# First weight tile of each token-phase projection in token form, with half of its low parts subtracted on GpSimd

## The chip, the cores and the metric

The kernel runs on one core of one Trainium2 chip. The metric is the device time of one execution in microseconds (us), the median of several runs. All numbers of the trace come from one profiled execution.

## The reference, cut to what matters

A two-layer block on 256 tokens of width 1024 is followed by a second block that holds, for these tokens, four SwiGLU feed-forwards, a short convolution and a windowed attention. The change lies in the second block's work on the tokens.

```python
def rmsnorm(x, g):
    xf = x.astype(jnp.float32)
    y = xf * lax.rsqrt(jnp.mean(xf * xf, axis=-1, keepdims=True) + RMS_EPS)
    return (y * g.astype(jnp.float32)).astype(x.dtype)

def adaln_in(x, g, shift, scale):
    return rmsnorm(x, g) * (1 + scale) + shift

def adaln_out(x, y, g, gate, weight):
    return x + weight * gate * rmsnorm(y, g)

def swiglu(h, w_gu, w_down):
    gu = h @ w_gu
    return (jax.nn.silu(gu[..., :D_FF]) * gu[..., D_FF:]) @ w_down

# of second_block, per layer i, for the tokens x
        x = ffn_sublayer(x, mx, 0, g[0], g[1], ffn_w_gu[i, 0], ffn_w_down[i, 0])
        hx = adaln_in(x, g[2], mx[3], mx[4])
        if use_attn:
            yx, yz = window_attention_mixer(hx, hz, attn_w_qkv[j], attn_w_o[j], attn_sink[j],
                                            cos, sin, not last)
        else:
            yx = short_conv_mixer(hx, conv_w_in[j], conv_w[j], conv_w_out[j])
        x = adaln_out(x, yx, g[3], mx[5], 1.0)
        x = ffn_sublayer(x, mx, 6, g[4], g[5], ffn_w_gu[i, 1], ffn_w_down[i, 1])
```

## The kernel before

The last 1,000 us of the kernel are the *token phase*: feed-forward x00, the convolution, feed-forwards x01 and x10, the attention, feed-forward x11, in this order. Each is a projection that reads normalised features (`hT`: 8 chunks of 128 features by 256 tokens, as a rounded part `hT_hi` and a rest `hT_lo`), some work of its own, and a projection back to the token form `x_tok` (two tiles of 128 tokens by 1024 features).

**Weights.** A weight tile is 1024 features by 512 columns. SyncE loads it into `raw`; it is then split in four *quarters* of two chunks each. ScalarE rounds a quarter (`split_hi`, L337: `w_hi`), VectorE subtracts (`split_lo`, L350: `w_lo` = `raw` - `w_hi`). There is one slot for each of the four quarters, so quarter k of the next tile can be rounded only after TensorE has finished with quarter k of this one (`used`). A product of one chunk is three matmuls: rounded by rounded, rounded by rest, rest by rounded.

**Forms of a product.** In *feature form* the weights stay in the array and the tokens move: `project_features` (three matmuls of 256 columns for each of 8 chunks and 4 blocks, 96 in a tile) and `project_wide` (L798 and L801: one matmul of 512 columns and one of 256 for the same, 64 in a tile). In *token form* the tokens stay and 512 weight columns move: per tile 8 chunks, 2 token tiles and 3 matmuls, 48 in all. The convolution uses the first, the feed-forwards' gate and up projection (11 tiles) the second, queries and keys (`project_tokens`) the third. In x00 alone, which takes over from the expert layer of the first block, tile 0 is in token form already: `first_tokens` makes token tile 0's half while the experts still run, `second_tokens` the other half, and the result is turned into feature form by transposes (`turn_hidden`, L2768) in the middle of tile 1.

**The entry.** Between one projection's end and the next one's start stands `token_norm`, five times (convolution, x01, x10, queries and keys, x11). In order: the sums of squares of the last output give 1/root (L2978, L2966, L2983); VectorE makes the gate column (L2840) and the scale column (L2915), and adds the scaled output to both tiles of `x_tok` (L2985, two instructions); ScalarE squares each tile and takes the root (L2892, L2894); VectorE normalises tile 0 in one instruction and tile 1 in two (L2925); TensorE broadcasts the gate row (L1094), transposes 16 blocks (L2867), and runs filler matmuls in between (`keep_busy`, L1034); ScalarE copies the gate row (L2898) and applies scale and shift to 8 chunks of 256 tokens (L2904), in five pieces (chunks 0, 1, 2-3, 4-5, 6-7); VectorE makes `hT_hi` and `hT_lo` of each piece (L2931, L2932), after which TensorE may use those chunks (`arrive`). ScalarE rounds the first three quarters of the next projection's first tile before the entry (`HI_EARLY` = 3) and the fourth in it; VectorE subtracts two quarters before the entry (`LO_EARLY` = 2), and the other two at its end, behind all features. Each engine works through its own instructions in the order written.

## Time and profile before

| | us |
|---|---|
| median of 3 runs | 3519.25 |
| lowest and highest of the 3 | 3514.08, 3525.2 |
| the profiled execution's own time | 3510.96 |
| its span, first to last instruction | 3509.2 |
| the token phase in it, from x00's first product to the end | about 1,001 |

The page gives TensorE 83% of the span, VectorE 68%, ScalarE 30%, GpSimd 28%; GpSimd has nothing to do after 2,500 us. Matmul rows are pipelined and overlap each other, so what a matmul costs is read from the start of one to the start of the next, not from its own duration.

### The profile page before, as it was taken

The page shows a single profiled execution, that of the slowest core. Times are in us where ns is not written, and L with a number is a line of the kernel's source. Part 1 is how long each engine was busy: PE and PEld are TensorE (multiplying, and loading weights), DVE is VectorE, ACT ScalarE, POOL GpSimd, SP SyncE. Part 2 cuts the span into 40 slices and gives each one's busy share as a digit, 9 for nine tenths or more (in the row PEclk, how much of TensorE's full clock was granted, in tenths as well). Part 3 has the DMA queues.
Part 4 walks back from the last instruction along what each step waited for, and adds up shares of the span by engine and source line. Part 5 has one row for each costly group of instructions (what it writes and reads, how often), then busy time and mean ns, then how long its engine had stood idle before and what let it go on. Part 6 is the DMA issues. An engine that isn't in the chain of part 4 may idle for free. (4 is left out here: it accounts for less than half of the span.)

```text
span 3509.2 us, 39792 instructions
## 1 busy us (share of the span) xinstructions
PE 2924.7 (83%) x14720; PEld 2170.4 (62%) x14720; DVE 2371.3 (68%) x3824; ACT 1048.5 (30%) x1586; POOL 971.5 (28%) x1028
## 2 busy tenths in 40 slices
PE   8899679858599879898599525766899999999999
PEld 6687378346386328685386212222588888887787
DVE  4657966677777756758766885455665665767665
ACT  4444210011100214542100101111254554545653
POOL 0000154565554660000255666666200000000000
PEclk9999689979799999998699758999999999999999
DMA  7765999999999994748999999999654465554253
GB/s 290 279 220 205 421 395 422 416 384 410 359 407 414 401 383 145 290 160 338 358 415 414 410 372 357 371 367 379 241 183 167 155 196 178 177 180 135 76 189 131
DMA packets 224550, 1034.12 MB, mean 295 GB/s; under 512 B 28816, under 2 KB 31376, under 8 KB 166288
## 3 DMA queue, kind: packets, MB, share of 16 engines
q0 software_dynamic: 147456, 536.94, 38.9%
q1 hardware_dynamic: 76944, 495.19, 38.5%
q8 instruction: 93, 1.52, 0.2%
q14 instruction: 57, 0.47, 0.0%
HBM read 1030.98 MB, written 1.05 MB: 294 GB/s over the span
## 5 line engine op out<-in xcount | busy, mean ns | idle before, releaser
L350 DVE TENSOR_TENSOR w_lo<-raw,w_hi 128x1024 fp32r<-128x1024 f32 (+1 forms) x460 | 546.9, 1204 | 417.2 <-ACT w_hi L337 416.0
L2214 POOL DMA_INDIRECT arena_layer<-in_peer_u,arena_layer x512 | 483.5, 944 | 1200.6 <-DVE arena_layer L2124 722.2
L2280 DVE CUSTOM_DVE_ANT_0 arena_layer<-arena_layer,ps 128x1024 f32<-128x1024 f32 x512 | 602.7, 1218 | 150.2 <-DMA arena_layer<-in_peer_u,arena_layer 107.9
L337 ACT ACTIVATE w_hi<-raw 128x1024 fp32r<-128x1024 f32 (+1 forms) x460 | 478.2, 1043 | 578.3 <-PE ps L742 377.3
L2276 DVE SCALAR_TENSOR_TENSOR ps<-arena_layer,ps 128x1024 f32<-128x1024 f32 x336 | 432.9, 1289 | 268.3 <-DMA arena_layer<-in_peer_v,arena_layer 231.5
L2214 POOL DMA_INDIRECT arena_layer<-in_peer_v,arena_layer x512 | 487.8, 953 | 316.2 <-DVE ps L2276 141.7
L798 PE MATMUL ps<-hT,w_hi 128*128 128x512 f32 x1376 | 482.0, 396 | 1.5 <-DVE hT L2932 1.5
L2314 PE MATMUL ps<-arena_layer,parts_context 128*128 128x512 f32 x704 | 352.2, 627 | 143.9 <-DMA arena_layer<-in_peer_v,arena_layer 108.3
L801 PE MATMUL ps<-hT,w_lo 128*128 128x256 f32 x1376 | 384.8, 280 | 0.0
L2314 PEld LDWEIGHTS ps<-arena_layer,parts_context 128*128 128x128 f32 x704 | 124.0, 194 | 369.5 <-issue 338.3
L742 PE MATMUL ps<-parts_context,w_whole 128*128 128x256 f32 x1216 | 271.3, 386 | 48.4 <-issue 30.6
L742 PE MATMUL ps<-hT,w_hi 128*128 128x256 f32 x1664 | 301.1, 284 | 4.0 <-DVE hT L1763 1.8
L798 PEld LDWEIGHTS ps<-hT,w_hi 128*128 128x128 f32 x1376 | 258.1, 188 | 63.8 <-issue 2.6
L742 PE MATMUL ps<-parts_context,raw 128*128 128x256 f32 x1280 | 283.6, 384 | 15.0 <-issue 15.0
L742 PEld LDWEIGHTS ps<-parts_context,w_whole 128*128 128x128 f32 x1216 | 235.6, 194 | 82.7 <-issue 49.5
L742 PEld LDWEIGHTS ps<-parts_context,raw 128*128 128x128 f32 x1280 | 246.8, 193 | 50.0 <-issue 15.6
L742 PEld LDWEIGHTS ps<-hT,w_hi 128*128 128x128 f32 x1664 | 259.4, 192 | 6.0 <-issue 6.0
L801 PEld LDWEIGHTS ps<-hT,w_lo 128*128 128x128 f32 x1376 | 259.6, 189 | 0.0
L742 PE MATMUL ps<-hT,w_lo 128*128 128x256 f32 x832 | 235.4, 283 | 0.0
L742 PE MATMUL ps<-w_hi,parts_ffn_x 128*128 128x512 f32 x704 | 220.8, 395 | 0.0
L742 PE MATMUL ps<-w_whole,parts_context 128*128 128x512 f32 (+1 forms) x352 | 156.3, 594 | 24.1 <-issue 23.8
L742 PE MATMUL ps<-w_hi,hT 128*128 128x512 f32 x512 | 161.4, 397 | 4.1 <-DVE hT L1008 3.3
(403 smaller groups left out, 3507.0 us busy)
## 6 DMA issues: line engine op xcount, KB each, us to landing
raw<-in_ffn_w_gu SPq DMA_DIRECT2D x122, 1024.0 KB
raw<-in_ffn_w_down SPq DMA_DIRECT2D x54, 1024.0 KB
raw<-in_w_ada SPq DMA_DIRECT2D x48, 1024.0 KB
raw<-in_w_in SPq DMA_DIRECT2D x44, 1024.0 KB
raw<-in_w_mod SPq DMA_DIRECT2D x40, 1024.0 KB
w_whole<-in_w_mod SPq DMA_DIRECT2D x32, 1024.0 KB
w_whole<-in_ffn_w_gu SPq DMA_DIRECT2D x32, 1024.0 KB
raw<-in_conv_w_in SPq DMA_DIRECT2D x18, 1024.0 KB
```

The source lines that it names most:

```text
L337: act.activation(self.hi[:, k, 0:g.chunks(t)[k] * g.cols], self.part(g, t, slot, k // 2, g.starts(t, k), g.starts(t, k + 1)), ACT.Copy).th ...
L350: dve.tensor_tensor(self.lo[:, k, 0:n], self.part(g, t, slot, k // 2, g.starts(t, k), g.starts(t, k + 1)), self.hi[:, k, 0:n].bitcast(F32) ...
L742: mm = pe.matmul(out_, stay, move, start=start and n == 0, stop=stop and n == len(combos) - 1, skip_group_check=True)
L798: pe.matmul(both.rearrange("p (k t) -> p k t", k=2), high[:, c, cols], hT_both[:, :, row, :], start=row == 0, stop=False, skip_group_check ...
L801: mm = pe.matmul(both[:, 0:SEQ], low[:, c, cols], hT_hi[:, row, :], start=False, stop=row == last, skip_group_check=True)
L2214: gp.indirect_dma_start(self.grow[:, slot % GR, :], None, self.tables[slot // half_way], bass.IndirectOffsetOnAxis(ap=self.index[:, k:k + ...
L2276: dve.scalar_tensor_tensor(out=self.tile, in0=row, scalar=cell, in1=self.tile, op0=ALU.mult, op1=ALU.add) \
L2280: dve.tensor_tensor_reduce(row, row, self.tile, 1.0, 0.0, ALU.mult, ALU.add, cell).then_inc(row_used.sem, 1)
L2314: mm = pe.matmul(ps[:, t, cols], self.diagonals[:, side, r, :], self.grow[:, k % GR, cols], start=opens and r == 0, stop=True, skip_group_ ...
```

## The change

Four things, in all five entries but where said:

1. **Features by token tile.** VectorE normalises both tiles in halves. Tile 0 is transposed, scaled, shifted and split first (pieces of 128 tokens instead of 256), and tile 1's normalisation comes between tile 0's third and fourth piece. ScalarE copies the gate row behind all features instead of ahead of them. Tile 1's 8 transposes are issued by TensorE inside the first products, ahead of chunk 6.
2. **Token form for tile 0.** The convolution, x01, x10 and x11 make tile 0 in token form (as x00 did already), and queries and keys in two passes, token tile 0's half first.
3. **Turning back.** x01, x10 and x11 get x00's four transposes in tile 1; the convolution gets a copy of the result by ScalarE, 8 transposes in tile 1 and a copy by VectorE.
4. **GpSimd subtracts** quarters 2 and 3 of the first tile's low parts, as soon as they are rounded and VectorE has done quarter 1.

The one filler matmul behind the transposes goes. The diff, cut:

```diff
+    def first_tokens(pe, place, x_parts, chunk_arrives=None, beside=None):
         for start, n, parts in weights.sections(pe, 0, 0, 0):
             for c in range(n):
                 row = start + c
+                if chunk_arrives is not None:
+                    chunk_arrives(pe, row)
+                if beside is not None and row == KC - 2:
+                    beside(pe)
...
+                if isinstance(t, int) and t == 0:
+                    if arrive_first is not None:
+                        first_tokens(pe, in_tokens[:, 0], hT, arrive_first, turn_second)
+                    second_tokens(pe, in_tokens[:, 1], hT, arrive_second)
                     return
-                if by_token and isinstance(t, int) and t == 1:
+                if isinstance(t, int) and t == 1:
...
+                if row_kept is not None:
+                    row_kept(pe)
...
+        def turn_tile(pe, t):
+            for pair in range(KC // 2):
+                if pair % 2 == 0:
+                    pe.wait_ge(x_normed.sem, normed_base + 2 * t + pair // 2 + 1)
+                for c in (2 * pair, 2 * pair + 1):
+                    at = c % 4 * SEQ + t * P
+                    mm = pe.transpose(ps[:, 2 + c // 4, at:at + P],
+                                      normed[:, t, c * P:(c + 1) * P], ident[:])
+                mm.then_inc(pair_turned.sem, 1)
...
-                pe.wait_ge(x_normed.sem, x_normed.at(1))
-                for c in range(KC):
-                    turn(0, c)
-                for pair in range(KC // 2):
-                    if pair % 2 == 0:
-                        pe.wait_ge(x_normed.sem, x_normed.at(2 + pair // 2))
-                    for c in (2 * pair, 2 * pair + 1):
-                        mm = turn(1, c)
-                    mm.then_inc(pair_turned.sem, 1)
-                keep_busy(pe, 1)
+                turn_tile(pe, 0)
+            @block.gpsimd
+            def _(gp):
+                g, t, _, _ = split_first
+                gp.wait_ge(lo_made.sem, g.index * QUARTERS + LO_EARLY)
+                weights.split_lo(gp, split_first, range(LO_EARLY, QUARTERS))
...
+                act.wait_ge(cols_ready.sem, cols_ready.at(1))
+                for t in range(TT):
+                    for at in PIECES:
+                        if at.start % 2 == 0:
+                            act.wait_ge(pair_turned.sem,
+                                        turned_base + t * (KC // 2) + at.start // 2 + 1)
+                        for c in range(at.start, at.stop):
+                            first = c % 4 * SEQ + t * P
+                            ins = act.activation(full[:, c, t * P:(t + 1) * P],
+                                                 ps[:, 2 + c // 4, first:first + P],
+                                                 ACT.Identity, bias=shift(c), scale=scol[:, c:c + 1])
+                        ins.then_inc(pair_modulated.sem, 1)
                 act.wait_ge(gate_row_made.sem, gate_row_made.at(1))
                 act.copy(rows[:, 0, :], ps[:, 1, :]).then_inc(gate_row_kept.sem, 1)
-                act.wait_ge(cols_ready.sem, cols_ready.at(1))
-                for at in PIECES:
-                    if at.start % 2 == 0:
-                        act.wait_ge(pair_turned.sem, pair_turned.at(at.start // 2 + 1))
-                    for c in range(at.start, at.stop):
-                        ins = act.activation(full[:, c, :],
-                                             ps[:, 2 + c // 4, c % 4 * SEQ:(c % 4 + 1) * SEQ],
-                                             ACT.Identity, bias=shift(c), scale=scol[:, c:c + 1])
-                    ins.then_inc(pair_modulated.sem, 1)
...
+                def normalise(t):
                     dve.wait_ge(x_rooted.sem, x_rooted.at(t + 1))
                     v.link(dve.reciprocal(stat[:, 12 + t:13 + t], stat[:, 10 + t:11 + t]))
-                    for part in range(1 + t):
-                        n = D // (1 + t)
-                        dve.tensor_scalar(normed[:, t, part * n:(part + 1) * n],
-                                          x_tok[:, t, part * n:(part + 1) * n],
+                    for part in range(2):
+                        cols = slice(part * (D // 2), (part + 1) * (D // 2))
+                        dve.tensor_scalar(normed[:, t, cols], x_tok[:, t, cols],
                                           stat[:, 12 + t:13 + t], None, ALU.mult) \
                            .then_inc(x_normed.sem, 1)
-                for n, at in enumerate(PIECES):
-                    dve.wait_ge(pair_modulated.sem, pair_modulated.at(n + 1))
-                    v.link(dve.tensor_copy(hT_hi[:, at, :], full[:, at, :]))
-                    dve.tensor_tensor(hT_lo[:, at, :], full[:, at, :], hT_hi[:, at, :].bitcast(F32),
-                                      ALU.subtract).then_inc(pair_split.sem, 1)
-                weights.split_lo(dve, split_first, range(LO_EARLY, QUARTERS))
+                def split(t, pieces):
+                    at_tile = slice(t * P, (t + 1) * P)
+                    for n in pieces:
+                        at = PIECES[n]
+                        dve.wait_ge(pair_modulated.sem, pair_modulated.at(t * len(PIECES) + n + 1))
+                        v.link(dve.tensor_copy(hT_hi[:, at, at_tile], full[:, at, at_tile]))
+                        dve.tensor_tensor(hT_lo[:, at, at_tile], full[:, at, at_tile],
+                                          hT_hi[:, at, at_tile].bitcast(F32),
+                                          ALU.subtract).then_inc(pair_split.sem, 1)
+                normalise(0)
+                split(0, (0, 1, 2))
+                normalise(1)
+                split(0, (3, 4))
+                split(1, range(len(PIECES)))
...
+            return arrive(0), lambda pe: turn_tile(pe, 1), arrive(1), row_kept
...
+            def turn_gate(pe, section):
+                if section != 2:
+                    return
+                pe.wait_ge(unit_free[0].sem, unit_free[0].at(2))
+                for c in range(4):
+                    for m in range(TT):
+                        mm = pe.transpose(ps[:, 2, c * SEQ + m * P:c * SEQ + (m + 1) * P],
+                                          gate_tokens[:, m, c * P:(c + 1) * P], ident[:])
+                mm.then_inc(hidden_turned.sem, 1)
             for t in range(6):
                 unit_wait(pe, t % 2, t // 2)
+                if t == 0:
+                    first_tokens(pe, in_tokens[:, 0], hT, arrive_first, turn_second)
+                    second_tokens(pe, in_tokens[:, 1], hT, arrive_second)
+                    continue
                 if t == 1:
                     row_kept(pe)
-                project_features(pe, t, blocks_of(t % 2), hT, chunk_arrives=None if t else arrive)
+                project_features(pe, t, blocks_of(t % 2), hT, arrive=turn_gate if t == 1 else None)
...
+                    product_wait(act, 0)
+                    act.copy(gate_tokens, in_tokens).then_inc(unit_free[0].sem, 1)
...
-                if t < 2:
-                    product_wait(dve, t)
-                    dve.tensor_copy(b_gate[:, 4 * t:4 * t + 4, :],
-                                    ps[:, t % 2, :].rearrange("p (b t) -> p b t", t=SEQ)) \
-                       .then_inc(unit_free[t % 2].sem, 1)
+                if t == 1:
+                    dve.wait_ge(hidden_turned.sem, hidden_turned.at(1))
+                    dve.tensor_copy(b_gate[:, 0:4, :], ps[:, 2, :].rearrange("p (b t) -> p b t", t=SEQ))
+                    product_wait(dve, 1)
+                    dve.tensor_copy(b_gate[:, 4:8, :], ps[:, 1, :].rearrange("p (b t) -> p b t", t=SEQ)) \
+                       .then_inc(unit_free[1].sem, 1)
...
-            project_tokens(pe, 0, tiles_of(0), hT, chunk_arrives=arrive)
+            first_tokens(pe, ps[:, 0, 0:512], hT, arrive_first, turn_second)
+            second_tokens(pe, ps[:, 0, 512:1024], hT, arrive_second)
```

Two places at x01's entry show how instructions move. `parts_conv_x` is the convolution's output, the input of the projection before; `columns` holds the identity of the transposes. TensorE before, from the filler at the entry's start to the first products in feature form:

```order
L1034 MATMUL ps<-level_mask,columns 128x256 x3
L1094 MATMUL ps<-columns,bcol 128x128 x8
L1034 MATMUL ps<-level_mask,columns 128x256 x3
L2867 MATMUL ps<-columns,y_tok 128x128 x16
L1034 MATMUL ps<-level_mask,columns 128x256
L2747 UNCONDITIONAL_BRANCH
L798 MATMUL ps<-hT,w_hi 128x512
L801 MATMUL ps<-hT,w_lo 128x256
```

TensorE after, the same stretch and on to the second half of the transposes (here the `L742` rows between are token tile 0's products of chunks 0 to 5, of which the first and the last stand):

```order
L1038 MATMUL ps<-level_mask,columns 128x256 x3
L1098 MATMUL ps<-columns,bcol 128x128 x8
L1038 MATMUL ps<-level_mask,columns 128x256 x3
L2869 MATMUL ps<-columns,y_tok 128x128 x8
L2752 UNCONDITIONAL_BRANCH
L742 MATMUL ps<-w_hi,hT 128x512 x2
L742 MATMUL ps<-w_lo,hT 128x512
```

```order
L742 MATMUL ps<-w_hi,hT 128x512 x2
L742 MATMUL ps<-w_lo,hT 128x512
L2869 MATMUL ps<-columns,y_tok 128x128 x8
L742 MATMUL ps<-w_hi,hT 128x512 x2
L742 MATMUL ps<-w_lo,hT 128x512
```

Eight of the sixteen transposes went from ahead of the first product to behind the products of chunks 0 to 5, and the filler is gone. VectorE before, from tile 1's normalisation to the last features and the two quarters of low parts:

```order
L2925 TENSOR_SCALAR y_tok<-x_tok,stat 128x512 x2
L2931 CAST hT<-arena_ffn_x 128x256
L2932 TENSOR_TENSOR hT<-arena_ffn_x,hT 128x256
L2931 CAST hT<-arena_ffn_x 128x256
L2932 TENSOR_TENSOR hT<-arena_ffn_x,hT 128x256
L2931 CAST hT<-arena_ffn_x 128x512
L2932 TENSOR_TENSOR hT<-arena_ffn_x,hT 128x512
L2931 CAST hT<-arena_ffn_x 128x512
L2932 TENSOR_TENSOR hT<-arena_ffn_x,hT 128x512
L2931 CAST hT<-arena_ffn_x 128x512
L2932 TENSOR_TENSOR hT<-arena_ffn_x,hT 128x512
L350 TENSOR_TENSOR w_lo<-raw,w_hi 128x1024 x2
```

VectorE after, from tile 0's normalisation to its fourth piece (there are six more pieces, and no L350, behind it):

```order
L2933 RECIPROCAL stat<-stat 128x1
L2936 TENSOR_SCALAR y_tok<-x_tok,stat 128x512 x2
L2946 CAST hT<-arena_ffn_x 128x128
L2947 TENSOR_TENSOR hT<-arena_ffn_x,hT 128x128
L2946 CAST hT<-arena_ffn_x 128x128
L2947 TENSOR_TENSOR hT<-arena_ffn_x,hT 128x128
L2946 CAST hT<-arena_ffn_x 128x2x128
L2947 TENSOR_TENSOR hT<-arena_ffn_x,hT 128x2x128
L2933 RECIPROCAL stat<-stat 128x1
L2936 TENSOR_SCALAR y_tok<-x_tok,stat 128x512 x2
L2946 CAST hT<-arena_ffn_x 128x2x128
L2947 TENSOR_TENSOR hT<-arena_ffn_x,hT 128x2x128
```

Tile 1's normalisation moved from ahead of all features to behind tile 0's third piece, and the two quarters (L350) left VectorE. GpSimd had no row here before; after, the entries of the convolution and of x01 are (the ISA row stands once, ahead of the first subtraction):

```order
L2886 UNCONDITIONAL_BRANCH
L350 ISA
L350 TENSOR_TENSOR w_lo<-raw,w_hi 128x1024 x2
L2886 UNCONDITIONAL_BRANCH
L350 TENSOR_TENSOR w_lo<-raw,w_hi 128x1024 x2
```

The two quarters now stand on GpSimd, with nothing else of the token phase. There are five such pairs, one for each entry.

## Rows read from the trace of the kernel before

**Rows 1.** Page: busy time by engine, and busy tenths in 40 slices.

```profile
PE 2924.7 (83%) x14720; PEld 2170.4 (62%) x14720; DVE 2371.3 (68%) x3824; ACT 1048.5 (30%) x1586; POOL 971.5 (28%) x1028
...
PE   8899679858599879898599525766899999999999
```

**Rows 2.** Waits of TensorE from 2512 us: us in total, times, longest.

```profile
PE ps L2867 <- DVE y_tok L2925: 3.7, 4, 0.9
...
PE ps L1094 <- DVE bcol L2840: 1.9, 4, 0.5
...
PE ps L798 <- DVE hT L2932: 1.5, 3, 0.5
```

**Rows 3.** Timeline, TensorE, x01's entry: start, length, engine, line, names, count [idle].

```profile
2791.68 1.46 PE L1034 MATMUL ps<-level_mask,columns 128*128 128x256 f32 x6
...
2797.89 2.19 PE L2867 MATMUL ps<-columns,y_tok 128*128 128x128 f32 x16 [0.93 <-DVE y_tok L2925]
...
2801.03 0.47 PE L798 MATMUL ps<-hT,w_hi 128*128 128x512 f32 x1 [0.51 <-DVE hT L2932]
```

**Rows 4.** Timeline, ScalarE, the same entry.

```profile
2793.72 1.04 ACT L337 ACTIVATE w_hi<-raw 128x1024 fp32r<-128x1024 f32 x1
...
2796.76 1.04 ACT L2892 ACTIVATE rows<-x_tok 128x1024 f32<-128x1024 f32 x1
...
2798.12 0.99 ACT L2898 COPY rows<-ps 128x1024 f32<-128x1024 f32 x1
2799.53 3.76 ACT L2904 ACTIVATE arena_ffn_x<-ps,modcol,scol 128x256 f32<-128x256 f32 x8 [0.41 <-PE ps L2867]
```

**Rows 5.** Timeline, VectorE, the same entry.

```profile
2794.05 2.48 DVE L2985 SCALAR_TENSOR_TENSOR x_tok<-y_tok,stat,x_tok 128x1024 f32<-128x1024 f32 x2
2796.88 0.16 DVE L2922 RECIPROCAL stat<-stat 128x1 f32<-128x1 f32 x1 [0.35 <-ACT stat L2894]
2797.08 0.75 DVE L2925 TENSOR_SCALAR y_tok<-x_tok,stat 128x1024 f32<-128x1024 f32 x1
...
2798.45 0.88 DVE L2925 TENSOR_SCALAR y_tok<-x_tok,stat 128x512 f32<-128x512 f32 x2
```

**Rows 6.** Timeline, x00's entry, pieces of 128 tokens: ScalarE, VectorE, then TensorE.

```profile
2506.82 2.91 ACT L2469 ACTIVATE parts_context<-ps,modcol,scol 128x128 f32<-128x128 f32 x8 [0.36 <-PE ps L2446]
...
2508.37 0.30 DVE L2655 CAST hT<-parts_context 128x256 fp32r<-128x256 f32 x1
2508.70 0.42 DVE L2656 TENSOR_TENSOR hT<-parts_context,hT 128x256 fp32r<-128x256 f32 x1
...
2506.41 1.04 PE L2446 MATMUL ps<-columns,y_tok 128*128 128x128 f32 x8
2507.28 0.60 PE L1034 MATMUL ps<-level_mask,columns 128*128 128x256 f32 x2
2508.02 0.70 PE L742 MATMUL ps<-w_hi,hT 128*128 128x512 f32 x2
```

**Rows 7.** Timeline, TensorE, x00: start of tile 1, its transposes, their end.

```profile
2513.58 0.39 PE L798 MATMUL ps<-hT,w_hi 128*128 128x512 f32 x1
...
2519.22 0.60 PE L2768 MATMUL ps<-columns,arena_ffn_x 128*128 128x128 f32 x4
2519.58 0.48 PE L798 MATMUL ps<-hT,w_hi 128*128 128x512 f32 x1
```

**Rows 8.** Stretches: PE busy (x), PEld, DVE, ACT, POOL, PEclk, DMA share, GB/s.

```profile
2698.00:2767.19 69.19, 69.19 (x576) 69.19 (x577) 41.92 (x48) 31.17 (x35) 0.00 (x0) 1.00 0.52 170
2801.03:2923.13 122.10, 122.10 (x705) 107.67 (x705) 86.81 (x103) 63.46 (x69) 0.00 (x0) 1.00 0.57 185
2993.80:3118.25 124.45, 124.45 (x705) 107.88 (x706) 86.81 (x103) 63.41 (x69) 0.00 (x0) 1.00 0.56 182
```

**Rows 9.** Timeline, entry of queries and keys: TensorE, then VectorE.

```profile
3181.60 1.53 PE L1034 MATMUL ps<-level_mask,columns 128*128 128x256 f32 x6 [1.85 <-PEq L3973]
...
3181.68 0.16 DVE L2840 SCALAR_TENSOR_TENSOR bcol<-modcol,columns 128x8 f32<-128x8 f32 x1
```

**Rows 10.** Line L2214, GpSimd, and L350, VectorE: ns shortest/median/longest, first and last start.

```profile
L2214 POOL DMA_INDIRECT arena_layer<-in_peer_v,arena_layer x512: 934/939/1966, 873.8 to 2487.6; - x171
...
L350 DVE TENSOR_TENSOR w_lo<-raw,w_hi x460: 691/1225/1270, 32.6 to 3496.4; 128x1024 fp32r<-128x1024 f32 x148, 128x512 fp32r<-128x512 f32 x6
```

## What was predicted, before the changed kernel had run

> **What bounds the kernel now.** Over the whole span TensorE is busiest with 83%, and the last ten slices of the page show it at nine tenths or more [rows 1]. That is the token phase, so a change there pays only where it shortens TensorE's own work or the gaps in it. I read the waits of TensorE in this phase next. Against the entries' own waits stand 3.7 us for normalised tokens (four times), 1.9 us for the gate column and 1.5 us for features [rows 2]; inside the feed-forwards there are none (TensorE is busy for all of 122.10 us in x01 [rows 8]). But TensorE's "busy" hides something: filler matmuls count as work. So the third view is the timeline of one entry, x01's. Its first filler starts at 2791.68 and the first product at 2801.03 [rows 3]. Of these 9.35 us nothing multiplies weights. Five entries make 47 us, 1.3% of the span, and this is all that the change can shorten.
>
> What sets those 9.35 us is the chain of small steps on ScalarE and VectorE. The last part of it: VectorE ends the two additions at 2794.05 + 2.48 = 2796.53 [rows 5]; ScalarE squares tile 1 from 2796.76 and is through with its root at 2798.12, then copies the gate row, and starts to scale and shift features at 2799.53 [rows 4], after the transposes of tile 1; VectorE splits the first piece, and TensorE starts at 2801.03.
>
> **The change, part by part**, on x01's times. First as if GpSimd disturbed nobody.
>
> *Earlier start.* Tile 0's normalisation begins at 2797.08; two halves of tile 1 take 0.88 [rows 5], so tile 0's first half is there at 2797.52. In x00, transposes start at 2506.41 and ScalarE's features at 2506.82, that is 0.41 later [rows 6]: 2797.93. ScalarE is free at 2798.12, since the gate row's copy moved behind [rows 4]. So ScalarE's two squares set the start, not the transposes. From the first activation of 128 tokens to the first product x00 takes 2508.02 - 2506.82 = 1.20 us [rows 6]. First product at 2799.32, **1.71 us earlier**. The copy, 0.99 us, is now hidden by tile 1's first products; it is wanted in tile 1's weights at the earliest.
>
> *Supply behind it.* A chunk of one token tile is three matmuls of 232 ns (x00: 5.56 us for 24, 2508.02 to 2513.58 [rows 6, 7]), 0.70 us. VectorE's piece of two chunks takes 0.30 + 0.42 [rows 6], a single one I take as 0.5. It has tile 0's third piece done at about 2800.5, then needs 0.88 + 0.2 for tile 1's normalisation and 0.7 for piece 4: 2802.3 to 2802.4, and TensorE wants chunk 4 at 2799.32 + 4 x 0.70 = 2802.1. **A stall of 0.3 us**, 0 to 0.6. Later pieces come in time, as TensorE turns tile 1 in between.
>
> *Transposes.* Eight of the sixteen move out of the gap, where they were free, into TensorE's full stretch: 0.87 us (2506.41 to 2507.28 [rows 6]). **+0.87**.
>
> *Form of tile 0.* 48 x 232 ns = 11.13 us. A wide tile takes 122.10 / 11 = 11.10 in x01 and 124.45 / 11 = 11.31 in x10; a tile of the convolution 69.19 / 6 = 11.53 [rows 8]. **0 for the feed-forwards** (0.2 less in x10), **-0.40 for the convolution**, 0 for queries and keys, whose form stays.
>
> *Turning back.* Four transposes took 0.36 us in x00 (2519.22 to 2519.58 [rows 7]): **+0.36 for each of three feed-forwards**. The convolution has eight: **+0.8**, between twice 0.36 and the 0.87 above. Their inputs, a silu and a product or one copy, are made in half a tile, 5.6 us; in x00 half of tile 1, 2513.58 to 2519.22 [rows 7], passes without a wait. If that cover were gone, up to 1 us each.
>
> Sums: feed-forward -1.71 + 0.3 + 0.87 + 0.36 = -0.18; convolution -1.71 + 0.3 + 0.87 + 0.8 - 0.40 = -0.14; queries and keys -1.71 + 0.3 + 0.87 = -0.54. All: 3 x -0.18 - 0.14 - 0.54 = **-1.2 us**. What was won at the start is paid back in transposes.
>
> *GpSimd's subtraction.* It takes two instructions of 1.2 us per entry off VectorE, which nobody waited for before but which the token form needs earlier (TensorE passes all four quarters within 5.6 us). The trace shows no arithmetic on GpSimd. Its only rows here are descriptor-making, 0.94 us in the median and up to 1.97 [rows 10] (one kind and one size, so something made it wait; no row says what). VectorE's same subtraction takes 1.2 us [rows 10]. I take twice that, 2.4 us, with ends at 1.2 and 3.6. That alone costs nothing: quarter 3 is rounded at 2793.72 + 1.04 = 2794.76 [rows 4], and even 3.6 us later it is in time. The question is whether it delays VectorE, which at 2794.76 is amid the additions, two inputs from SBUF each, and next normalises. I take it that it does, since GpSimd's own instruction is seen to be stretched to twice its length while VectorE works [rows 10]. GpSimd asks while VectorE's additions run back to back, gets in at 2796.53, and holds VectorE until 2798.93. Then the first half is there at 2799.37, features start 0.41 later at 2799.78, and the first product 1.20 later at 2800.98, where it was before. Cost of the hold: 1.66 us (0.46 with 1.2 us, 2.86 with 3.6 us, 0 where nothing is held). Queries and keys have it worse. There a new block begins, TensorE's first filler is at 3181.60 and VectorE's gate column at 3181.68 [rows 9], and GpSimd can do both quarters only from here, over both additions: 1.7 to 3.7 us, I take 2.7.
>
> The Trainium skill, "SBUF — State Buffer", section "Who interferes with whom", says that a VectorE instruction with two SBUF inputs contends with a GpSimd instruction that reads SBUF, and that the shared pair of ports is held for the whole instruction. No row of before shows it: VectorE's L350, part of it beside GpSimd's descriptor work, stays within 1.27 us [rows 10]. By that rule the hold is there and the sum is positive, without it -1.2 us. The Trainium skill, "GPSIMD Engine Reference", section "Performance versus the Vector engine", gives a tensor_tensor on GpSimd 1.96 times VectorE's time; by it the subtraction would take an estimated 2.35 us, and the sum would be as below within 0.2 us.
>
> **Sum of the forecast**: -1.2 + 4 x 1.66 + 2.7 = **+8.1 us**. The profiled execution took 3510.96 us (span 3509.2), so it would take 3519.1; the median of three runs, 3519.25, lies 8.3 above that execution, and the forecast for the median is **3527 us**. The spread of the three runs is 11 us, so 4 us of the result are noise either way.
>
> **Rivals.**
> *No hold-up.* The two engines read side by side. For it: VectorE's L350 is never longer than 1.27 us in the whole trace [rows 10]. Against: GpSimd did no reading of this kind there. 3519.25 - 1.2 = **3518 us**.
> *GpSimd gets in one instruction sooner* (the slower side). It asks at 2794.76, and the first addition ends at 2795.29; if it is served then, the second addition ends at 2795.29 + 2.4 + 1.24 = 2798.93. ScalarE's square of tile 1 waits for it, and tile 0's features stand behind that square on ScalarE: +0.09 + 1.36 (2796.76 to 2798.12 [rows 4]) + 1.20 gives 2801.58, 2.26 later than undisturbed. -1.2 + 5 x 2.26 + 2 for queries and keys = +12.1: **3531 us**. It decides whenever the subtraction is issued before the first addition's end, as here, and a waiting GpSimd goes ahead of VectorE's next instruction.
> *TensorE changes pace.* x01 and x10 run the same instructions at the same clock (1.00) in 122.10 and 124.45 us [rows 8]. Nothing in the rows says why. New code in front of the loops could move x01 and x11 to the slower pace (+4.7 us) or x10 to the faster (-2.3). About **3523 us** with half a hold-up.
>
> **How the numbers follow.** Forecast 0.42, no hold-up 0.30, sooner GpSimd 0.18, pace or anything else 0.10. A measurement can tell 0.3%, 10.5 us, from no change: below 3508.7 or above 3529.8. Above lie a quarter of the forecast (0.11), most of the slower rival (0.13) and a little of the rest (0.04): 0.28. Below lies the tail of no hold-up and a change of pace: 0.06. The gap bounds it: five times 1.71 us is 8.6 us, so no reading of this change reaches 10.5 us. Within: 0.66. The range, 3512 to 3537, takes in a hold of 0 to 3.6 us and the noise.
>
> **What would show it.** Right: GpSimd rows of about 2.4 us on `w_lo`; VectorE's normalisation of tile 0, or an addition, starting late or drawn out while one runs; the first product 9 to 9.5 us after the first filler; eight transposes inside tile 0 and four in tile 1. No hold-up: that distance is 7.6 us. Sooner GpSimd: the gap is between the two additions, and the distance is near 9.9. Wrong altogether: waits of TensorE inside tile 0 or at tile 1's start of more than 1 us.

## The result, and the profile after

| | before | after |
|---|---|---|
| median of six runs, us | 3517.43 | 3536.26 |
| ratio, with its 95% interval | | 1.0055 [1.0045, 1.0065] |
| span of the profiled execution, us | 3509.2 | 3535.3 |
| token phase in it: x00's first product to the end, us | 1001.2 | 1020.4 |

The change makes the kernel slower by 0.55%, 18.8 us in the medians. The spans differ by 26.1 us, but 6.9 of them lie ahead of x00's first product (2508.02 before, 2514.90 after), where nothing was changed. The token phase, from there to the end, is longer by 19.2 us, close to the medians' 18.8. All that follows is counted in this phase. x00, where nothing was changed, took 180.65 us before and 180.61 after; other feed-forwards can differ by 2.3 us between two executions of the same kernel, as e12 below shows.

The page after, busy time by engine:

```profile
PE 2936.0 (83%) x14634; PEld 2174.0 (61%) x14634; DVE 2380.1 (67%) x3863; ACT 1056.4 (30%) x1624; POOL 998.3 (28%) x1038
```

It hardly differs from [rows 1]. The waits of TensorE from 2515 us on do (us in total, times, longest):

```profile
PE ps L2869 <- DVE y_tok L2936: 10.9, 5, 2.3
PE ps L1098 <- DVE bcol L2847: 4.0, 5, 1.1
PE ps L742 <- DVE hT L2947: 2.1, 4, 0.8
```

Against [rows 2], the wait for normalised tokens rose from 3.7 to 10.9 us, though only half as many of them are waited for, and the one for the gate column from 1.9 to 4.0. The timeline of x01's entry on TensorE, which answers to [rows 3]:

```profile
2800.35 1.46 PE L1038 MATMUL ps<-level_mask,columns 128*128 128x256 f32 x6
2802.28 2.05 PE L1098 MATMUL ps<-columns,bcol 128*128 128x128 f32 x16 [0.48 <-DVE bcol L2847]
2804.17 1.46 PE L1038 MATMUL ps<-level_mask,columns 128*128 128x256 f32 x6
2807.95 1.54 PE L2869 MATMUL ps<-columns,y_tok 128*128 128x128 f32 x8 [2.32 <-DVE y_tok L2936]
2809.90 0.76 PE L742 MATMUL ps<-w_hi,hT 128*128 128x512 f32 x1 [0.40 <-DVE hT L2947]
```

The distance from first filler to first product is 9.55 us, 0.2 more than before. The transposes start 7.6 us after the first filler (6.2 before), and TensorE idles 2.32 us ahead of them instead of 0.93. GpSimd, then VectorE, in the same entry, against [rows 5]:

```profile
2799.07 2.38 POOL L350 TENSOR_TENSOR w_lo<-raw,w_hi 128x1024 fp32r<-128x1024 f32 x1 [97.42 <-ACT w_hi L337]
2803.51 2.71 POOL L350 TENSOR_TENSOR w_lo<-raw,w_hi 128x1024 fp32r<-128x1024 f32 x1 [2.06 <-ACT w_hi L337]
```

```profile
2800.55 1.41 DVE L3018 TENSOR_TENSOR y_tok<-ps,rows 128x512 f32<-128x512 f32 x2 [3.17 <-PE ps L742]
...
2802.72 4.58 DVE L3007 SCALAR_TENSOR_TENSOR x_tok<-y_tok,stat,x_tok 128x1024 f32<-128x1024 f32 x2
2807.23 0.15 DVE L2933 RECIPROCAL stat<-stat 128x1 f32<-128x1 f32 x1
2807.41 0.88 DVE L2936 TENSOR_SCALAR y_tok<-x_tok,stat 128x512 f32<-128x512 f32 x2
```

The two additions, one row of two instructions, take 4.58 us instead of 2.48. GpSimd's second subtraction is released at 2803.51, while the first addition runs (to 2804.01). The second addition ends at 2807.30, 1.09 after GpSimd's end at 2806.22. So GpSimd went in between the two. The convolution's, x10's and x11's entries look the same; in the convolution's and x10's GpSimd's first subtraction also holds the gate column's instruction (L2847), 0.73 us instead of 0.16. In x01's entry, shown here, its first subtraction disturbs nothing: L3018, one input from PSUM and one from SBUF, takes 1.41 us as before, beside it. The entry of queries and keys is different, since both subtractions run there one behind the other, from the block's start (GpSimd, then VectorE):

```profile
3199.30 4.67 POOL L350 TENSOR_TENSOR w_lo<-raw,w_hi 128x1024 fp32r<-128x1024 f32 x2 [195.37 <-POOLq L4018]
```

```profile
3199.33 2.35 DVE L2847 SCALAR_TENSOR_TENSOR bcol<-modcol,columns 128x8 f32<-128x8 f32 x1
...
3201.86 4.38 DVE L3007 SCALAR_TENSOR_TENSOR x_tok<-y_tok,stat,x_tok 128x1024 f32<-128x1024 f32 x2
```

While the first runs, the gate column's instruction takes 2.35 us; the second goes ahead of the first addition. The additions end 6.99 us after the first filler, in the kernel before 3.21 (3181.60 [rows 9] to 3184.81): 3.8 us late. The row of before:

```profile
3182.33 2.48 DVE L2985 SCALAR_TENSOR_TENSOR x_tok<-y_tok,stat,x_tok 128x1024 f32<-128x1024 f32 x2
```

In the other four entries they end 2.1 us late (x01, x11) or 2.4 us (convolution, x10). ScalarE in x01's entry again, against [rows 4]:

```profile
2804.04 1.06 ACT L2901 ACTIVATE rows<-x_tok 128x1024 f32<-128x1024 f32 x1 [0.61 <-DVE x_tok L3007]
...
2807.34 1.06 ACT L2901 ACTIVATE rows<-x_tok 128x1024 f32<-128x1024 f32 x1 [1.82 <-DVE x_tok L3007]
...
2808.72 2.88 ACT L2914 ACTIVATE arena_ffn_x<-ps,modcol,scol 128x128 f32<-128x128 f32 x8
```

It waits 1.82 us for the second addition, and tile 0's features stand behind that square. Last, stretches of TensorE (PE busy, PEld, DVE, ACT, POOL, PEclk, DMA share, GB/s). The first five are the 18 matmuls of chunks 0 to 5 in each entry, then come x01's and x10's gate and up projections as in [rows 8], and a part of x11's:

```profile
2705.32:2709.68 4.36, 4.36 (x18) 3.33 (x19) 3.23 (x10) 1.72 (x5) 0.00 (x0) 1.00 0.13 53
2809.90:2815.02 5.12, 5.12 (x18) 4.10 (x19) 3.23 (x10) 1.71 (x5) 0.00 (x0) 0.81 0.16 66
3007.60:3014.43 6.83, 6.83 (x19) 5.32 (x20) 3.23 (x10) 1.71 (x5) 0.00 (x0) 0.59 0.12 52
3209.06:3214.28 5.22, 5.22 (x19) 4.19 (x20) 3.23 (x10) 1.71 (x5) 0.00 (x0) 0.79 0.01 6
3339.57:3344.39 4.82, 4.82 (x18) 3.90 (x19) 3.22 (x10) 1.72 (x5) 0.00 (x0) 0.86 0.17 71
...
2809.90:2936.20 126.30, 126.30 (x701) 109.04 (x701) 86.41 (x111) 65.62 (x77) 0.00 (x0) 0.99 0.53 174
3007.60:3135.63 128.03, 128.03 (x700) 110.26 (x701) 86.40 (x111) 65.65 (x77) 0.00 (x0) 0.98 0.52 172
3358.08:3465.57 107.49, 107.49 (x611) 93.28 (x610) 73.45 (x85) 53.00 (x56) 0.00 (x0) 1.00 0.57 185
```

Two things show. The same 18 matmuls take 4.36 us where the clock was granted in full, and up to 6.83 where it was at half, 1.2 GHz, for part of the stretch. Before, the whole phase was at 2.4 GHz but for its last 4 us. And the wide matmuls (the last row: 608 of them) take 353.6 ns a pair in all feed-forwards; before, x01 and x11 took 347.

Where the 19.2 us went, phase by phase (distance: first filler to first product; body: from there to the next first filler, or to the end):

| | distance before, after | body before, after |
|---|---|---|
| convolution | 9.34, 9.81 | 93.69, 95.03 |
| x01 | 9.34, 9.54 | 183.44, 187.90 |
| x10 | 9.34, 9.80 | 187.80, 191.64 |
| queries and keys, attention | 7.70, 9.81 | 119.01, 120.93 |
| x11 | 9.34, 9.58 | 191.53, 195.69 |
| sum of the differences | +3.5 | +15.7 |

(Distances are taken from unrounded times, so they can differ by 0.01 us from those of the rows.)

So three questions: what the subtraction on GpSimd costs, why the clock falls, and why the wide matmuls are slower.

### The profile page after: what moved, and what is told of

Read it like the earlier page. It is cut to its first block and busy times, and to the rows that moved or that the text cites. A ratio compares the mean times of both kernels' runs of the same rounds, so it can differ in the third digit from the quotient of the medians.

```text
span 3535.3 us, 39732 instructions
## 1 busy us (share of the span) xinstructions
PE 2936.0 (83%) x14634; PEld 2174.0 (61%) x14634; DVE 2380.1 (67%) x3863; ACT 1056.4 (30%) x1624; POOL 998.3 (28%) x1038
## 5 line engine op out<-in xcount | busy, mean ns | idle before, releaser
L350 DVE TENSOR_TENSOR w_lo<-raw,w_hi 128x1024 fp32r<-128x1024 f32 (+1 forms) x450 | 535.8, 1204 | 417.6 <-ACT w_hi L337 415.3
L798 PE MATMUL ps<-hT,w_hi 128*128 128x512 f32 x1280 | 452.9, 399 | 0.0
L801 PE MATMUL ps<-hT,w_lo 128*128 128x256 f32 x1280 | 359.5, 281 | 0.0
L742 PE MATMUL ps<-parts_context,w_whole 128*128 128x256 f32 x1216 | 271.9, 386 | 49.9 <-ACTq L1045 17.7
L742 PE MATMUL ps<-parts_context,raw 128*128 128x256 f32 x1280 | 282.3, 382 | 14.7 <-issue 14.6
L742 PE MATMUL ps<-hT,w_hi 128*128 128x256 f32 x1600 | 289.6, 284 | 3.5 <-DVE hT L1767 1.8
L742 PEld LDWEIGHTS ps<-parts_context,w_whole 128*128 128x128 f32 x1216 | 236.0, 194 | 84.4 <-issue 51.0
L798 PEld LDWEIGHTS ps<-hT,w_hi 128*128 128x128 f32 x1280 | 240.5, 188 | 59.9
L742 PEld LDWEIGHTS ps<-parts_context,raw 128*128 128x128 f32 x1280 | 245.6, 192 | 49.5 <-issue 15.6
L350 POOL TENSOR_TENSOR w_lo<-raw,w_hi 128x1024 fp32r<-128x1024 f32 x10 | 25.5, 2558 | 814.7 <-ACT w_hi L337 619.3
L742 PEld LDWEIGHTS ps<-hT,w_hi 128*128 128x128 f32 x1600 | 249.4, 192 | 5.2 <-issue 5.1
L801 PEld LDWEIGHTS ps<-hT,w_lo 128*128 128x128 f32 x1280 | 241.8, 189 | 0.2
L742 PE MATMUL ps<-hT,w_lo 128*128 128x256 f32 x800 | 226.3, 283 | 0.0
L742 PE MATMUL ps<-w_hi,parts_ffn_x 128*128 128x512 f32 x704 | 221.1, 395 | 0.0
L742 PE MATMUL ps<-w_hi,hT 128*128 128x512 f32 x640 | 205.7, 403 | 8.0 <-DVE hT L1012 5.5
```

What stands on the lines that cost most here:

```text
L350: dve.tensor_tensor(self.lo[:, k, 0:n], self.part(g, t, slot, k // 2, g.starts(t, k), g.starts(t, k + 1)), self.hi[:, k, 0:n].bitcast(F32) ...
L742: mm = pe.matmul(out_, stay, move, start=start and n == 0, stop=stop and n == len(combos) - 1, skip_group_check=True)
L798: pe.matmul(both.rearrange("p (k t) -> p k t", k=2), high[:, c, cols], hT_both[:, :, row, :], start=row == 0, stop=False, skip_group_check ...
L801: mm = pe.matmul(both[:, 0:SEQ], low[:, c, cols], hT_hi[:, row, :], start=False, stop=row == last, skip_group_check=True)
```

## The experiments

### GpSimd taken out: e1

```diff
-            @block.gpsimd
-            def _(gp):
...
-                weights.split_lo(gp, split_first, range(LO_EARLY, QUARTERS))
...
                 normalise(0)
+                weights.split_lo(dve, split_first, (2,))
                 split(0, (0, 1, 2))
                 normalise(1)
                 split(0, (3, 4))
+                weights.split_lo(dve, split_first, (3,))
                 split(1, range(len(PIECES)))
```

> The changed kernel with the two quarters of low parts back on VectorE (one behind tile 0's normalisation, one behind tile 0's last piece), nothing on GpSimd. Theory (GpSimd's fourth-quarter subtraction sits between VectorE's two additions and delays everything behind): the additions take 2.5 us together again instead of 4.6, the distance from first filler to first product falls from 9.55 us (x01) to about 8.1 us (7.6 and 0.45 for the quarter put in), the granted clock stays at its upper level, and the token phase, from x00's first product to the end, falls from 1020.4 us to about 1007. Rival (smaller pieces and the token form are the loss, GpSimd is not): additions shorter, but the token phase stays above 1015. On the pace of wide matmuls: if the token form ahead of them causes 353 ns for a pair, it stays so; if it is GpSimd's doing, x01 and x11 go back to 347.

Measured: ratio to the kernel before 1.0025 [1.0013, 1.0037], token phase 1009.5 us. The additions are back at 2.48 us, and the distance is 8.02 us in four entries and 7.8 in queries and keys. VectorE in x01's entry:

```profile
2785.32 2.48 DVE L3002 SCALAR_TENSOR_TENSOR x_tok<-y_tok,stat,x_tok 128x1024 f32<-128x1024 f32 x2
...
2788.34 0.88 DVE L2929 TENSOR_SCALAR y_tok<-x_tok,stat 128x512 f32<-128x512 f32 x2
2789.14 1.22 DVE L350 TENSOR_TENSOR w_lo<-raw,w_hi 128x1024 fp32r<-128x1024 f32 x1
```

GpSimd's part accounts for 10.9 of the 19.2 us. The clock still fell in two entries, each time for 3.4 us: at the first filler of queries and keys (3175.78), and in x11's first products. The 18 matmuls in x01 and in x11, which have the same idle times in front of them (0.65 us ahead of the transposes, 0.99 ahead of the first product):

```profile
2790.97:2795.37 4.40, 4.40 (x18) 3.19 (x18) 4.23 (x11) 1.36 (x4) 0.00 (x0) 1.00 0.00 0
3311.90:3317.71 5.81, 5.81 (x18) 4.55 (x19) 4.27 (x11) 1.36 (x4) 0.00 (x0) 0.71 0.09 17
```

All wide matmuls stayed at 353.6 ns a pair, so that is not GpSimd's doing.

### GpSimd's part alone, in the kernel before: e2

```diff
-                weights.split_lo(dve, split_first, range(LO_EARLY, QUARTERS))
+                dve.wait_ge(lo_made.sem, split_first[0].index * QUARTERS + QUARTERS)
+
+            @block.gpsimd
+            def _(gp):
+                g, t, _, _ = split_first
+                gp.wait_ge(lo_made.sem, g.index * QUARTERS + LO_EARLY)
+                weights.split_lo(gp, split_first, range(LO_EARLY, QUARTERS))
```

> The kernel before with one part of the change: GpSimd subtracts quarters 2 and 3 of each entry's first tile, all else as before. Theory: the two additions stretch from 2.48 to about 4.6 us in each entry, the distance from first filler to first product grows from 9.35 to about 11.4 us, and the token phase from 1001.2 to about 1011.5 us, plus up to 3 us where the granted clock falls after the longer idle time. Rival (the hold-up needs the changed order of ScalarE and VectorE): additions at 2.48 us and 1001 us.

Measured: ratio 1.0043 [1.0028, 1.0058], additions 4.58 us, token phase 1018.8 us. The distances are 11.80, 11.53, 11.79, 11.48 and 11.26 us, 12.8 us more in all, where I had put 10. The additions and the normalisation in x01's entry:

```profile
2802.51 4.59 DVE L2992 SCALAR_TENSOR_TENSOR x_tok<-y_tok,stat,x_tok 128x1024 f32<-128x1024 f32 x2
2807.20 0.76 DVE L2925 TENSOR_SCALAR y_tok<-x_tok,stat 128x1024 f32<-128x1024 f32 x1
```

The normalisation itself is not longer. Counted from the first filler, the additions end later than in the kernel before by 2.4, 2.1, 2.4, 3.8 and 2.1 us, together 12.7, which accounts for the 12.8. The 3.8 are those of queries and keys, where GpSimd holds the gate column as well. The clock fell in every one of the five entries (for 3.4 us each, from 2703.4, 2809.2, 3007.1, 3198.3 and 3338.2), in queries and keys at the first filler, ahead of the additions. One part of the change, alone, costs 17.6 us, nearly as much as the whole. But some 2.4 us of them are x01 at the slower pace, though no tile of it is in token form here. Its gate and up projection, against 122.10 us in [rows 8] (the clock, at half for its first 0.9 us, explains 0.5 us):

```profile
2811.67:2936.64 124.97, 124.97 (x707) 108.27 (x705) 84.72 (x101) 63.42 (x69) 0.00 (x0) 1.00 0.53 173
```

### GpSimd behind the additions, the order of the forecast: e5

```diff
-                weights.split_lo(gp, split_first, range(LO_EARLY, QUARTERS))
+                weights.split_lo(gp, split_first, (2,))
+                gp.wait_ge(x_added.sem, x_added.at(TT))
+                weights.split_lo(gp, split_first, (3,))
```

> The changed kernel, but GpSimd's subtraction of the fourth quarter waits until both additions are done. This is the order that the forecast took. Theory (a running GpSimd subtraction holds up whatever VectorE instruction with two inputs or at double rate comes next): the additions take 2.48 us, GpSimd runs for 2.4 us from their end, tile 0's normalisation, one input from SBUF, starts about 2 us late or is drawn out, and x01's distance from first filler to first product is 9.3 to 9.5 us, token phase about 1020 us. Rival (only instructions with two inputs from SBUF are held up): the normalisation is not delayed and the distance falls to about 7.6 to 8.1 us, token phase about 1008.

Measured: ratio 1.0055 [1.0036, 1.0074], token phase 1018.1 us, x01's distance 9.34 us. GpSimd, then VectorE, in x01's entry:

```profile
2803.33 2.35 POOL L350 TENSOR_TENSOR w_lo<-raw,w_hi 128x1024 fp32r<-128x1024 f32 x1 [3.83 <-DVE x_tok L3009]
```

```profile
2800.77 2.48 DVE L3009 SCALAR_TENSOR_TENSOR x_tok<-y_tok,stat,x_tok 128x1024 f32<-128x1024 f32 x2
2803.60 0.16 DVE L2935 RECIPROCAL stat<-stat 128x1 f32<-128x1 f32 x1 [0.35 <-ACT stat L2905]
2803.80 2.56 DVE L2938 TENSOR_SCALAR y_tok<-x_tok,stat 128x512 f32<-128x512 f32 x2
```

The additions take 2.48 us, but now the normalisation takes 2.56 instead of 0.88 us: its first half starts at 2803.80 and ends at 2805.96, 0.28 after GpSimd's end. So an instruction with one input from SBUF is held up too, one that runs at 0.48 us for 512 elements. The hold is the whole of GpSimd's rest, for the addition and for the normalisation alike. The clock fell in four entries here, so the phase is not a clean price of the order.

### Only quarter 2 on GpSimd: e6

```diff
-                weights.split_lo(gp, split_first, range(LO_EARLY, QUARTERS))
+                weights.split_lo(gp, split_first, (2,))
...
                 split(0, (3, 4))
+                dve.wait_ge(lo_made.sem, split_first[0].index * QUARTERS + 3)
+                weights.split_lo(dve, split_first, (3,))
```

> The changed kernel with quarter 2 on GpSimd and quarter 3 on VectorE behind tile 0's last piece. Theory: GpSimd's one instruction ends before the additions in x01 and x11, so these entries take the undisturbed 7.6 us; in the convolution and x10 it holds the gate column by 0.6 us and the distance is about 7.9; queries and keys, where it can only start with the block, stay near 9. Clock at its upper level but for one or two stretches. Token phase about 1009 us, still 7 above the kernel before, because transposes and the slower pace of wide matmuls stay. Rival (nearly all of the loss was GpSimd): token phase at 1002 us or below.

Measured: ratio 1.0018 [1.0005, 1.0032], token phase 1008.0 us, distances 7.94, 7.67, 7.93, 7.91 and 7.67 us. TensorE in x01's entry:

```profile
2798.80 1.46 PE L1038 MATMUL ps<-level_mask,columns 128*128 128x256 f32 x6
...
2804.74 1.10 PE L2869 MATMUL ps<-columns,y_tok 128*128 128x128 f32 x8 [0.66 <-DVE y_tok L2936]
2806.47 0.47 PE L742 MATMUL ps<-w_hi,hT 128*128 128x512 f32 x1 [0.63 <-DVE hT L2947]
```

This is the undisturbed start of the forecast, 1.67 us earlier than before, and here the clock never fell until the kernel's last 6 us. Queries and keys cost less than I had expected (7.91, not 9). GpSimd's one instruction there (3191.39 to 3193.74) met VectorE's short instruction for the gate column (L2847, 128 x 8), which took 1.98 us instead of 0.16, and the additions started at 3193.95: the hold is paid, 0.2 us more than before in sum. Yet the phase is 6.8 us longer than before: the body pays what the start wins.

### Filler for the clock: e3 and e8

```diff
-                keep_busy(pe, 3)
+                keep_busy(pe, 12)
                 turn_tile(pe, 0)
```

> The changed kernel with 12 instead of 3 filler matmuls ahead of tile 0's transposes, which fill the 2.0 to 2.3 us in which TensorE idles there. Theory (the granted clock falls because TensorE idles longer ahead of the first product): no stretch at the lower level in the token phase, token tile 0's 18 matmuls ahead of tile 1's transposes take 4.2 us in every entry instead of 4.4, 5.1, 6.8, 5.2 and 4.8, the token phase falls by 5 us to about 1015, and the first product comes when it came. Rival (the clock falls for another reason, such as the shape of the matmuls in front): the five stretches stay as they are, 1020 us.

Measured: ratio 1.0060 [1.0046, 1.0073], token phase 1022.4 us. The clock stayed at 2.4 GHz through the phase but for its last 4 us, and the 18 matmuls took 4.35 to 4.38 us in every entry. But one call of the filler shows as two matmuls in the trace, so that 12 calls ran over and the first product came 1.1 to 1.4 us later. The same with 7 calls, e8:

> The changed kernel with 7 instead of 3 calls of the filler ahead of tile 0's transposes. In the trace one call is two matmuls of 0.216 us, so the 12 calls tried before took 5.2 us and ran 1.1 to 1.4 us over; 7 take 3.0 and fit. Theory: first product as late as in the changed kernel (9.5 to 9.8 us), clock at its upper level through the token phase, tile 0's first 18 matmuls in 4.4 us in all entries, token phase 1020.4 - 5 = about 1015.5 us. Rival: the clock still falls, 1020.

Measured: ratio 1.0049 [1.0033, 1.0064], token phase 1015.8 us, distances as in the changed kernel (9.55 in x01). Four of its stretches of 18 matmuls (columns as above):

```profile
2807.36:2811.71 4.35, 4.34 (x18) 3.33 (x19) 3.22 (x10) 1.72 (x5) 0.00 (x0) 1.00 0.21 87
3004.34:3008.70 4.36, 4.36 (x19) 3.33 (x20) 3.22 (x10) 1.71 (x5) 0.00 (x0) 1.00 0.20 79
3203.33:3207.69 4.36, 4.36 (x19) 3.33 (x20) 3.22 (x10) 1.72 (x5) 0.00 (x0) 1.00 0.01 6
3332.94:3337.29 4.35, 4.35 (x18) 3.33 (x19) 3.22 (x10) 1.72 (x5) 0.00 (x0) 1.00 0.21 87
```

The fallen clock costs 1020.35 - 1015.81 = 4.5 us of the 19.2. The expectation of a full clock through the phase was missed in one place: it fell at the first filler of queries and keys (3193.82, for 3.4 us), which cost nothing, as TensorE waited there anyway (distance 9.81 as in the changed kernel).

Idle time goes with the fall but does not settle it. Outside queries and keys, TensorE idled 2.0 to 2.6 us ahead of the transposes in 12 entries (changed kernel, e2, e5), and the clock fell in 10 of them. In the 44 entries of the other eleven executions it idled there at most 0.93 us, and the clock fell in 2: x11 in e1 and the convolution in e7, both with 0.99 us of idle ahead of the first product as well, like six others of e1 and e7 that kept it. At the first filler of queries and keys TensorE has waited 1.8 us in every execution, and the clock fell in 5 of 14 (e1, e2, e5, e7, e8). What decides in such a case is open.

### The pace of wide matmuls: e4, e7, e9, e10, e12

The last filler call of the entry, left out in the kernel before (e4):

```diff
                     mm.then_inc(pair_turned.sem, 1)
-                keep_busy(pe, 1)
```

> The kernel before without the one filler matmul behind the transposes, a part of the change. It asks what sets the pace of the wide matmuls, 347 or 353 ns for a pair in different feed-forwards. If what stands right ahead of the phase sets it, at least one of x01, x10, x11 changes its pace, by 2.3 us each; if not, all stay as before (x01 and x11 at 347, x10 at 353) and the token phase stays at 1001.2 us within 0.5.

Measured: ratio 1.0006 [0.9991, 1.0021], token phase 1001.1 us. The sum is as before, but x10 and x11 have changed places (x01, x10, x11):

```profile
2806.99:2929.09 122.10, 122.10 (x705) 107.67 (x705) 86.81 (x103) 63.45 (x69) 0.00 (x0) 1.00 0.56 185
2999.76:3121.87 122.11, 122.11 (x704) 106.74 (x705) 86.80 (x103) 63.41 (x69) 0.00 (x0) 1.00 0.56 185
3321.26:3445.71 124.45, 124.44 (x704) 107.88 (x705) 86.82 (x103) 63.42 (x69) 0.00 (x0) 1.00 0.55 183
```

Two more kernels follow from that: e9 has no last filler in front of x10 and in x00's entry, and e10 has two calls in front of x01, x10, x11 and x00's second half. Their edits are alike; this is e9's:

```diff
-            keep_busy(pe, 1, ps[:, 0, 512:768])
+            keep_busy(pe, 0 if last else 1, ps[:, 0, 512:768])
...
-                keep_busy(pe, 1)
+                keep_busy(pe, last_filler)
...
-                          (mod_cols(l, k + 2, 0), gain_cols(l, gain + 1), weight))
+                          (mod_cols(l, k + 2, 0), gain_cols(l, gain + 1), weight),
+                          {(1, 0): 0}.get((l, k), 1))
```

> The kernel before, with the last filler call kept in front of x01 and x11 and taken away in front of x10 and in x00's entry, after what e4 showed (without it x10 fell to 347 ns a pair and x11 rose to 353). If the pace follows from what runs ahead of each phase in a fixed way, x10 runs at 347 again and x01 and x11 stay there: token phase 1001.2 - 2.3 = 998.8 us, and 996.5 if x00 changes too. If it is set anew at random, some other set of phases is slow. In time this is 0.07 to 0.13%, at the edge of what a comparison of runs can tell.

> The kernel before with two calls instead of one of the last filler in front of x00's second half, x01, x10 and x11. It asks for the same thing as e9 from the other side. If the filler count ahead of a phase decides, at least two phases change their pace against the kernel before (x00 and x10 at 353, x01 and x11 at 347); if only its presence does, all four stay. The first products come at most 0.1 us later, since the second call (0.43 us) ends inside the wait for features of 0.5 us.

Measured: ratios 1.0000 [0.9988, 1.0012] and 1.0008 [0.9991, 1.0024]. In both, x01, x10 and x11 take 122.1 us and x00 stays slow; the token phase is 998.8 us in both. That looked like an answer, until the kernel before was profiled once more:

> The kernel before, unchanged, profiled once more. It asks whether the pace of a feed-forward's wide matmuls belongs to the kernel or to the execution. If to the kernel: x10 at 353 ns a pair, x01 and x11 at 347, x00 at 353, token phase 1001.2 us within 0.3. If to the execution: another set is slow, and the token phase is 998.8 or 1003.5 us, for instance; then the differences of 2.3 us in e4, e9 and e10 say nothing on their fillers.

Measured: ratio 1.0001 [0.9988, 1.0014], token phase 998.8 us, with x10 at 122.10 us this time. So for feed-forwards that start in wide form, the pace belongs to the execution, and the fillers of e4, e9 and e10 need explain nothing. Over these five executions 13 of 15 such feed-forwards ran at 347 ns a pair; with e2, where x01 and x10 were slow, it is 14 of 18.

It is different where tile 0 is in token form. In the changed kernel and in e1, e3, e5, e6 and e8, x01, x10 and x11 were at 353.6 ns, 18 of 18, and x00, which has token form everywhere, in every execution. e7 puts one filler call between tile 0 and tile 1 in e1's kernel:

```diff
                 if isinstance(t, int) and t == 1:
+                    keep_busy(pe, 1, ps[:, 2, 0:256])
                     project_wide(pe, t, j, turn, between=turn_hidden)
```

> The kernel of e1 (both quarters on VectorE) with one filler matmul of 256 columns between tile 0 in token form and tile 1 in wide form, in all feed-forwards. If the slower pace of the wide matmuls (353 instead of 347 ns a pair) is carried over from the token-form matmuls that run straight ahead of them, at least one feed-forward changes to 347 ns, 2.2 us less for each; if the pace has another cause, all four stay at 353 and the filler costs 0.4 us each.

Measured: ratio 1.0013 [0.9998, 1.0027], token phase 1005.8 us. The same 608 matmuls in x01 and in x10:

```profile
2826.39:2931.86 105.47, 105.47 (x611) 92.25 (x610) 73.43 (x85) 53.02 (x56) 0.00 (x0) 1.00 0.58 187
3019.84:3127.33 107.49, 107.49 (x611) 93.22 (x610) 73.44 (x85) 53.05 (x56) 0.00 (x0) 1.00 0.57 185
```

x01 and x11 came to 347 ns, x10 and x00 did not. With e11 below, 5 of 6 such feed-forwards with the filler were fast, and none of 18 without. x00, which had the same filler in both, stayed slow both times, so that a filler is not enough by itself.

### The best form of the change: e11

This is e6 with e7's filler.

> e6 (quarter 2 on GpSimd, quarter 3 on VectorE) with e7's filler between tile 0 and tile 1: the best form of the change that these runs point to. e6 had 1008.0 us in the token phase; x01 and x11 at the faster pace give back 1.9 us each: 1004.3 us, so still 3 us above the kernel before. If the sum of transposes is the rest (8 a entry inside the products, 4 or 8 for turning back), no placing of the subtraction can bring it below 1001.2.

Measured: ratio 1.0011 [0.9998, 1.0025], token phase 1002.2 us. It is 2 us better than expected, since x10 was fast as well. Of the kernel before there are executions of 1001.2 and of 998.8 us, so no form of the change that was tried beats it. With x01, x10 and x11 at the faster pace in both, the phase is 1002.2 us in e11 and 998.8 in e12, 3.4 us longer with the change. By their times, e11 and e7 can't be told from the kernel before.

| kernel | token phase, us | ratio to before |
|---|---|---|
| before, and once more (e12) | 1001.2, 998.8 | 1.0001 |
| e3, filler that runs over | 1022.4 | 1.0060 |
| changed | 1020.4 | 1.0055 |
| e2, GpSimd's part alone | 1018.8 | 1.0043 |
| e5, GpSimd behind the additions | 1018.1 | 1.0055 |
| e8, filler that fits | 1015.8 | 1.0049 |
| e1, both quarters on VectorE | 1009.5 | 1.0025 |
| e6, quarter 2 on GpSimd | 1008.0 | 1.0018 |
| e7, e1 and a filler in front of tile 1 | 1005.8 | 1.0013 |
| e11, e6 and that filler | 1002.2 | 1.0011 |

## Why the prediction was right or wrong

**The time and the direction.** 3536.3 us lies in the range of 3512 to 3537, by less than a microsecond, and that is luck: the range was made for a hold of 0 to 3.6 us and for noise, and two other terms, clock and pace, came on top. The forecast of 3527 us and "no change that a measurement can tell" did not come true. The kernel is slower by 0.55%, which had a chance of 0.28. In the phase, 8.1 us were forecast and 19.2 measured. Of the 11.1 between, the hold makes 2.5, the clock 4.5 and the pace 4.8; the start, transposes, stalls and the convolution's form together came out 0.7 better.

**Earlier start, undisturbed: right for four entries.** -1.71 us forecast, -1.67 measured in e6 (x01 and x11), by the path that was named: ScalarE's second square ends the chain. For queries and keys no run shows it: 7.80 us in e1 and 7.91 in e6, against 7.70 before. In e1 the clock fell there at the first filler, in e6 GpSimd held the gate column.

**GpSimd's subtraction: right in kind and length, wrong in place.** It takes 2.38 us (2.4 forecast) and holds VectorE up. The forecast's ground for a hold, a GpSimd instruction of 1.97 us "while VectorE works", was not in [rows 10], which does not tell what ran beside it. The trace before bears it out in one direction. That instruction starts 0.06 us behind the second of two subtractions on VectorE (2453.04) and ends 0.8 us after it, while the subtractions keep their 1.2 us:

```profile
2453.10 1.97 POOL L2214 DMA_INDIRECT arena_layer<-in_peer_v,arena_layer  x1 [0.30 <-issue]
```

```profile
2451.90 2.35 DVE L350 TENSOR_TENSOR w_lo<-raw,w_hi 128x1024 fp32r<-128x1024 f32 x2
```

I took it to get in behind both additions. In four entries it went in between them, as the rival said: the additions end 2.1 to 2.4 us late, and ScalarE's square of tile 1 with everything behind it. In queries and keys it went ahead of both. The forecast had 9.3 us for the five holds. In the changed kernel the distances add up to 3.5 us more than before where undisturbed they would be an estimated 8.4 less (five times 1.67), so that the hold costs some 12. By e1, which needs 0.4 us an entry for a quarter on VectorE, taking GpSimd out gives 10.9 us, part of which is clock. e5 ran the order I had forecast: x01's distance there is 9.34 us, and 9.30 was the forecast. The error of place is 0.2 us an entry (9.54 against 9.34). The rest is the gate column, 0.3 us in two entries, and queries and keys, where 2.7 us were forecast and the additions end 3.8 late. The Trainium skill, "SBUF — State Buffer", section "Who interferes with whom", has a rule for it: a VectorE instruction with two SBUF inputs contends with a GpSimd instruction that reads SBUF, and so does one in a mode that uses both ports, while one with at most one SBUF input outside such a mode does not. The trace agrees for two inputs (the second addition at 3.4 us instead of 1.3) and for L3018, with one PSUM input, at its old length beside GpSimd. e5's normalisation has one SBUF input and took 2.16 us for a half instead of 0.48, which the rule allows if it runs in such a mode; no run here tells the mode.

**The clock: missing from the sum.** I read the filler as work that hides idle time and looked up that its removal costs nothing, but not what a longer wait in front of the transposes does. TensorE idled there 0.93 us before and 2.0 to 2.3 after, and the first products then ran in part at 1.2 GHz in four of five entries (not in the convolution's, with 2.02 us of idle). 4.5 us, shown by e8. That the longer wait brings the fall is borne out by 10 of 12 such entries against 2 of 44 others, not by every one. The hold on VectorE thus cost more than its own length.

**The pace: named as a rival, of the right size, and given 0.10 together with anything else.** x01 and x11 went to the slower pace, 2.0 us on the 608 matmuls of each, 0.1 in the rest of tile 1, and 0.3 in the projection behind: some 4.8 us. I had put +4.7 for this case. What I had not seen is that it goes with the token form: x00 in [rows 7] ran tile 1 at 176 ns a matmul, and I read there only that half a tile passes without a wait. "0 for the feed-forwards" in the term on tile 0's form failed by some 2.3 us in each of x01 and x11. What sets the pace stays open: x01 was slow in e2 without any token form, and x00 stayed slow with a filler.

**Transposes and stalls: right, a little high.** Eight transposes take 0.79 us, not 0.87; turning back 0.35 and 0.79 (0.36 and 0.8 forecast); the stall of chunk 4 is 0.2, not 0.3 us (4.36 for 18 matmuls of 231 ns). The convolution's better form gave its 0.4 us: its body is 1.3 us longer, and 0.79 + 0.79 + 0.2 - 0.4 is 1.4.

The sum again, with measured terms, against the kernel before: distances +3.5, clock +4.5, pace +4.8, transposes 5 x 0.79 + 3 x 0.35 + 0.79 = +5.8, stalls +1.0, the convolution's form -0.4. That is 19.2 of 19.2 us; the pace and the stalls carry some tenths of rounding each, and pace counts against an execution of the kernel before in which x10 was slow.

## What to carry to other kernels

Work given to GpSimd is only off the path if VectorE has nothing to do while it runs: 2.4 us of subtraction cost 2.1 us of the critical chain where it met an addition and 1.7 where it met a normalisation (9.34 against 7.67 in x01's entry), and nothing where it met an instruction that reads PSUM. Whoever lengthens an idle stretch of TensorE should look at the clock behind it and fill it in the same step, and count the filler's calls in the trace, since too many are as bad as too few. And before work is moved out of a gap in front of a saturated engine, price it at its full cost behind the gap: here 1.7 us an entry was won and 1.0 to 1.8 us paid in transposes and stalls, and the best form tried, with one subtraction left on GpSimd, was still 3.4 us longer than the kernel before at the same paces.

## What had not been expected of the hardware

- The same program of matmuls, at the same granted clock of 2.4 GHz, runs at one of two steady paces through 100 us and more: 346.7 or 353.3 to 353.6 ns for a matmul of 512 and one of 256 columns. In feed-forwards that start in wide form it varies from execution to execution (14 of 18 fast, e2's among them). Straight behind matmuls in token form x01, x10 and x11 had the slow one 18 times of 18, and with a filler of 256 columns in between 5 of 6 were fast; x00 was slow in all 14 executions, two of them with that filler. What sets it is open. No run tells whether it is the kind of the matmul in front or the moment at which the phase starts.
- A GpSimd instruction that waits goes in between two VectorE instructions issued back to back. It does so even though VectorE's next one has no semaphore to wait for: released at 2803.51 during the first addition, it ends at 2806.22, and the second addition, started at 2803.92, ends at 2807.30.
- In e2 the clock fell in all five entries though the fillers were those of the kernel before. In four of them what differs is the length of the wait behind the fillers, in x01's entry 0.93 us in the kernel before and 2.60 us in e2. The fifth, at the first filler of queries and keys, has no such difference, and it came in e1, e5, e7 and e8 too.
